# Differential attention on TensorE: two steps' scores in a row, then two steps' values

### Which function is being tuned?

```python
def _diff_attention(q, k, v, lam):          # 8 heads, 2 x 64 for q and k, 128 for v
    for i in range(S // Q_BLOCK):           # S = 2048
        q0, q1 = i * Q_BLOCK, (i + 1) * Q_BLOCK
        s = jnp.einsum('bhrqd,bhrkd->bhrqk', q[:, :, :, q0:q1], k[:, :, :, :q1]) * scale
        mask = chunk_id[q0:q1, None] >= chunk_id[None, :q1]
        p = jax.nn.softmax(jnp.where(mask, s, -jnp.inf), axis=-1)
        a = p[:, :, 0] - lam * p[:, :, 1]
        outs.append(jnp.einsum('bhqk,bhkd->bhqd', a, v[:, :, :q1]))
```

### What was edited?

Only the loop that orders TensorE's work is changed; the other engines' programs stay. Steps go in pairs: the additional work of both, both scores, both values. Where a pair's first step is a diagonal one, the second's additional work stands between the two values.

```diff
-    done = 0
-    for s_ in range(8 * NSTEP + 1):
-        first = s_ > 0 and DSTEPS[(s_ - 1) % NSTEP][1] == 0
-        while done <= s_ + first and done < 8 * NSTEP:
-            beside(done)
-            done += 1
-        if s_ + 2 < 8 * NSTEP:
-            scores(s_ + 2)
-        if s_ > 0:
-            values(s_ - 1)
+    for s_ in range(0, 8 * NSTEP, 2):
+        qb, j = DSTEPS[s_ % NSTEP]
+        beside(s_)
+        if j != qb:
+            beside(s_ + 1)
+        for ahead in (s_ + 2, s_ + 3):
+            if ahead < 8 * NSTEP:
+                scores(ahead)
+        values(s_)
+        if j == qb:
+            beside(s_ + 1)
+        values(s_ + 1)
     turn_results(31)
```

### Where does the old version spend its time?

The page is one execution under the profiler, slowest core; times in us unless marked ns, Lnnn a source line. Parts: engine busy times, 40 slices in busy tenths (PEclk is TensorE's granted clock), DMA queues, the critical chain, the costliest instruction groups (busy, mean ns, idle before and its releaser), DMA issues.

```text
span 2712.8 us, 46464 instructions; the slowest of 8 cores (2696.2 to 2712.8 us)
## 1 busy us (share of the span) xinstructions
PE 2455.7 (91%) x15408; PEld 1247.3 (46%) x15408; DVE 1379.6 (51%) x2971; ACT 980.6 (36%) x1518; POOL 502.6 (19%) x681
## 2 busy tenths in 40 slices
PE   3999999979999997997888888888999999999996
PEld 1444444334444443445666666543443454444442
DVE  1444455556556553215777777633473353443346
ACT  3311111334444443112767666741372151111113
POOL 1100000010110111004555555411350020000002
PEclk9999999989999998998999999989999999999998
DMA  8333201240321203221000000014303552233003
GB/s 203 46 47 51 45 8 27 78 93 1 47 31 18 32 1 47 41 41 25 14 14 14 10 10 10 9 40 62 56 9 62 113 103 37 44 47 47 9 1 125
DMA packets 87206, 116.51 MB, mean 43 GB/s; under 512 B 2880, under 2 KB 77632, under 8 KB 86976
## 3 DMA queue, kind: packets, MB, share of 16 engines
q0 software_dynamic: 76272, 76.58, 18.9%
q1 hardware_dynamic: 10704, 36.95, 4.0%
HBM read 173.33 MB, written 16.78 MB: 70 GB/s over the span
## 4 chain that ended last, share of the span: by engine, by line
PE 78%; DVE 10%; issue 5%; DMA 4%; ACT 2%; POOL 2%; DVEq 0%; ACTq 0%; POOLq 0%; SPq 0%
PE ps L304 11%; PE ps L311 11%; PE ps L327 11%; PE ps L836 8%; PE ps L575 8%; PE ps L569 6%; PE ps L831 4%; PE ps L1277 3%; PE ps L659 2%; PE ps L1200 2%; PE ps L1252 2%; DMA sb_slot<-ffn_u 2%; PE ps L1828 2%; PE ps L1184 1%; DVE sb_X L1470 1%
## 5 line engine op out<-in xcount | busy, mean ns | idle before, releaser
L369 ACT ACTIVATE sb_arena<-ps 128x512 f32<-128x512 f32 x176 | 104.8, 596 | 761.1 <-PE ps L304 761.1
L400 DVE TENSOR_TENSOR sb_arena<-sb_arena,ps 128x512 bf16<-128x512 f32 x176 | 121.0, 688 | 488.1 <-PE ps L311 480.0
L1368 ACT ACTIVATE sb_X<-ps 128x1024 bf16<-128x1024 f32 (+1 forms) x288 | 274.7, 975 | 111.2 <-PE ps L1277 106.4
L836 PE MATMUL ps<-sb_slot,sb_HT 128*128 128x512 bf16 x1024 | 244.5, 383 | 14.6 <-ACT sb_arena L927 7.7
L311 PE MATMUL ps<-sb_HT,sb_slot 128*128 128x512 bf16 x896 | 216.0, 385 | 13.7 <-DMA sb_slot<-ffn_u 13.7
L327 PE MATMUL ps<-sb_slot,sb_arena 128*128 128x512 bf16 x960 | 217.0, 381 | 4.9 <-DVE sb_X L407 4.7
L407 DVE SCALAR_TENSOR_TENSOR sb_X<-ps,sb_X 128x512 f32<-128x512 f32 x288 | 193.4, 687 | 29.1 <-PE ps L327 22.9
L304 PE MATMUL ps<-sb_HT,sb_slot 128*128 128x512 bf16 x768 | 190.0, 392 | 11.7 <-DMA sb_slot<-ffn_g 6.8
L569 PE MATMUL ps<-sb_HT,sb_slot 128*128 128x512 bf16 x768 | 187.5, 388 | 11.9 <-DMA sb_slot<-app_w 7.5
L575 PE MATMUL ps<-sb_arena,sb_slot 128*128 128x512 bf16 x768 | 185.5, 385 | 0.0
L1277 PE MATMUL ps<-sb_X 128*128 128x130 bf16 x2176 | 180.0, 225 | 3.8 <-DVE sb_arena L1456 1.9
(11 more groups left out here) (233 smaller groups left out, 3834.4 us busy)
## 6 DMA issues: line engine op xcount, KB each, us to landing
xs<-sb_X SPq DMA_DIRECT2D x4, 2048.0 KB, 7.6
sb_slot<-app_w POOLq DMA_DIRECT2D x16, 512.0 KB, 5.4
y<-sb_X SPq DMA_DIRECT2D x16, 512.0 KB, 2.8
sb_slot<-ffn_d POOLq DMA_DIRECT2D x7, 1024.0 KB, 15.0
sb_slot<-ffn_u POOLq DMA_DIRECT2D x6, 1024.0 KB, 12.8
sb_X<-x SPq DMA_DIRECT2D x3, 2048.0 KB, 28.7
sb_slot<-app_r POOLq DMA_DIRECT2D x8, 768.0 KB, 8.2
sb_slot<-diff POOLq DMA_DIRECT2D x8, 768.0 KB, 7.3
```

Source lines behind the costliest of these rows:

```text
L400: dve.tensor_tensor(K.AT[b % 2][:, c, :], K.SG[cnt % 2], K.ps[2 + cnt % 2], ALU.mult).then_inc(K.f_mul, 1)
L836: ins = pe.matmul(ps[bank], K.HT[:, k, ts_], w[:, k, :], start=k == 0, stop=k == 7)
L1368: act.activation(K.PT[s_ % 3][:, :, 0:n], K.ps2[s_ % 2][:, :, 0:n], AF.Exp, scale=0.125).then_inc(K.d_exp, 1)
```

### How fast was the old version?

| | before |
|---|---|
| median of 3 runs | 2724.2 us (2715.17 to 2727.71) |
| the profiled execution's own time | 2714.37 us |
| its span on the slowest core | 2712.8 us |
| TensorE busy over the span | 2455.7 us (91%) |
| VectorE, ScalarE, GpSimd busy | 51%, 36%, 19% |
| TensorE busy, 1370 to 1430 us, inside the branch | 53.43 of 60 us, granted clock 0.99 |
| VectorE, ScalarE busy there | 43.78 us, 42.70 us |

### Did it help?

Change in run time: +0.72%.

| | before | after |
|---|---|---|
| median | 2721.49 us (4 runs, 2715.17 to 2727.71) | 2740.38 us (4 runs, 2739.1 to 2744.68) |
| the profiled execution's own time | 2714.37 us | 2739.1 us |
| its span on the slowest core | 2712.8 us | 2737.6 us |

The ratio is 1.0072, 95% interval 1.0045 to 1.01: the changed kernel is slower by about 0.7%, 19 us. The order of TensorE in the differential attention is all that differs, and its stretch can be timed by itself in a trace, from the start of the first scores to the start of the last. This stretch is called the branch here. It took 508.4 us in the mean of the eight cores before and 530.1 us after, and it spreads by at most 7 us between the cores of one execution.

What follows compares the result with a forecast made beforehand. The prediction took TensorE to pace the differential attention, with VectorE holding it at the transposes. It set 17 us more idle time against a 10 us gain: 5 to 7 us longer, 2729 us, range 2700 to 2754.

Steps and rivals of the forecast that it cites:

- 14 to 28 us of TensorE time saved: Score matmuls: 144 of 288 entries go at 0.10 us, 14 us; cheaper second scores steps may save as much again.
- Half of it is seen: Differential attention: roughly half of TensorE's saving lies outside VectorE's chain between q/k transposes and shortens the time, 7 to 14 us.
- 17 us more idle time, between the two q/k transposes of a group: Between a nine-step group's two transposes, less TensorE work is left as cover: 0.6 us a group, 28 groups, 17 us.
- with only a projection and a transpose as cover: Where a block ends on an even step, TensorE must wait for both copies of its sums; no separate size given.
- Waits for ScalarE's copies out of bank 6 may add some: Bank 6: ScalarE's copies come only 1.3 us behind their scores, so waits for them may add time; no size given.
- The result transposes lose a step of cover: Strongest way to slower: result transposes, already waiting 19.7 us, lose cover and ScalarE waits aren't absorbed, about 2750 us; no chance given.
- Within half a per cent: Whole kernel: the time stays within 0.5% of 2724.2 us, chance 0.37.
- slower: Whole kernel: the time gets longer by over 0.5%, chance 0.36.

### Why the range held and the direction was left open

- **The main cause.** The changed order is slower because of two places in each head. There a block ends on the first step of a pair (steps 8 and 26), and the next block begins on the second. TensorE's stretch from the first scores to the last, the branch, grew from 508.4 to 530.1 us. With the pairs broken up at those places alone (steps 8 to 11 and 26 to 29) it fell by 17.1 us to 513.0 us, and the kernel ran at 0.9996 of the kernel before, where the changed one runs at 1.0072. Two kinds of wait met at these places: that of the next block's first values for VectorE's copies of the ended sums (2.7 us before, 30.3 us after, 1.6 us with the places broken up), and that of the pair's second scores for the exponential of the step two earlier (8.1, 29.6 and 8.3 us). No run took away one kind without the other, so how they share the 17.1 us is open.
- **"14 to 28 us of TensorE time saved."** Right. In the mean of the cores TensorE's time outside its waits is 17 us shorter than in the kernel before (420.3 against 437.3 us), and 21 us shorter than the 441.6 us of a kernel that differs from the changed one by the pairing alone. A pair's scores take 0.54 us from start to start, two single steps 0.32 us each and one entry of 0.10 us more. The Trainium skill, "TensorEngine Tiling (Array Packing)", section Key Properties, says that "Mode switching requires drain". The traces fit that in so far as an entry from 128-row values into the 64-row scores costs 0.10 us; that a drain is what takes the time, no run shows.
- **"Half of it is seen."** Wrong: none was seen. The forecast took the saving outside VectorE's chains as a gain. But with the pairing alone undone the branch took 529.8 us, against 530.1 us with it. Pairing brought 22 us of waits for its 21 us, 13 of them for the exponential: a pair's second scores come sooner than their exponential. At the two places these waits were 0.8 to 1.0 us without the pairing and 1.4 to 1.7 us with it.
- **"17 us more idle time, between the two q/k transposes of a group."** The size was off and so was the place. All waits in the branch grew by 39 us. The one that was forecast to grow, of the second q/k transpose for the scaled q and k, fell from 37.2 to 16.8 us. What the forecast said of VectorE's chain, that it keeps its length, held in three of a head's four groups: from one transpose to the next passed 5.4 to 5.6 us where 5.6 to 5.8 us had passed before. In the fourth, with the block of one step, it was 6.9 us after 5.8. In every second group the wait only came earlier in it, at the next block's first values (19.8 us in all), so that much of this wait replaced the other.
- **The block end "with only a projection and a transpose as cover".** It was named, but got no price of its own in the sum, though the two block ends are where the loss is. That cover is none: VectorE copies the transpose out before it copies the sums, so the wait starts when the transpose ends and lasts 1.28 us: two copies of VectorE, one behind the other (0.69 and 0.42 us), and the way there and back. 14 of the 24 waits for the copies are of this kind, and 8 more are for the sums of a block of one step, which VectorE reaches late. The wait for the exponential at the same pairs had no term in the forecast.
- **Does such a wait only move?** Mostly. With VectorE's copies put ahead of the transpose's copy, 18 us of it vanished from where it stood and 2.9 us from the branch; the rest came back at the next copies and the next transpose. With TensorE's next work put in front of the waiting values and the pairs broken up, the two places gave back 7.9 and 8.6 us, for 21 and 29 us less of both kinds of wait. A wait on the list is worth far less than it lasts.
- **"Waits for ScalarE's copies out of bank 6 may add some."** Right, 8.7 us. **"The result transposes lose a step of cover", the strongest way to slower.** Wrong: their wait was 21.9 us before and 23.4 us after.
- 2729 us was forecast, in a range of 2700 to 2754 us, and 2740.38 us was measured: 19 us longer, where the sum had 5. The sum had the direction right with a gain that was never seen and a loss at the wrong place, and that the time lies in the range owes more to the range's width than to the sum. "Within half a per cent" (0.37) and "slower" (0.36) were held equally likely. With the two block ends priced at the 17 us that they proved to be worth, in place of the 17 us for the groups, and the gain at nothing, the sum would have come to 2741 us.

What stays open: with the pairs broken up at both places the branch is still 4.6 us longer than before (513.0 against 508.4 us), though TensorE has 20 us less to do there. The 32.5 us of waits for bank 6 are the new ones in that kernel, but no run took them away alone. Nor was the simplest repair tried, the transpose moved back ahead of the block's last values with the pairs kept.

### What carries over to other kernels?

When two kinds of work are grouped to save a switch, look first at the steps where an accumulator changes hands: find what the waiting instruction needs, and everything that stands ahead of it in the other engine's program. Work that the other engine must answer ahead of the awaited one is no cover. Don't add up waits as if each cost what it lasts: time the stretch with them taken out. And before grouping producers, follow one buffer around its loop: where the release of the buffer is issued last before the next group, the engines take turns. With the scores paired and the values left single, that made 85.1 us of waits.

### What did the runs show of the hardware?

- Eight matmuls of 64 rows by 256 columns in a row took 0.54 us from start to start of what followed, four took 0.32 us. With the entry that is saved (0.10 us), a pair costs 0.2 us less than two single steps.
- The granted clock doesn't explain why the changed kernel is slower: the mean of the eight cores in the branch was 0.96 before and after. With the pairing alone undone it was 0.98, and the branch was as long as with it. It goes with most of the 7 us between the cores of the changed kernel's execution. Their waits are alike (109.3 to 110.6 us), while TensorE's own time is 417.0 us at a clock of 0.97 on core 0 and 424.4 us at 0.95 on core 4.
- One such fall on core 4: behind 2.75 us of waiting for the scaled results, the 16 projections of v at 1511.34 took 1.91 us and the same 16 at 1515.12 took 1.06 us; the granted clock from 1510 to 1514 us was 0.62 in the mean, most of the way from full clock (2.4 GHz) down to the lower level (1.2 GHz, 0.5). In the kernel with VectorE's copies put first, the same 16 behind another wait of 2.75 us took 1.06 us, so the wait alone doesn't decide it.
